# Order of the first loads, of the first projection and of the mask conversion in a fused hybrid decoder layer

### What does this kernel compute?

```python
hn = rms_norm(h, attn_norm_gain[layer])
proj = hn @ w_in[layer]
qa, ka, va, qb, kb, vb = jnp.split(proj, SPLITS, axis=-1)
...
qa = apply_partial_rope(rms_norm(qa, q_norm_a[layer]), cos, sin)
...
oa, _ = banded_attention(qa.reshape(b, s, N_KV_HEADS_A, GROUP_A, HEAD_DIM), ka, va,
                         WINDOW_A - 1, sinks_a[layer].reshape(N_KV_HEADS_A, GROUP_A))
ob = dilated_attention(qb, kb, vb)
mix = jnp.concatenate([oa.reshape(b, s, WIDTH_QA), ob.reshape(b, s, WIDTH_B)], axis=-1)
h = h + mix @ w_out[layer]
hn = rms_norm(h, mlp_norm_gain[layer])
h = h + jnp.square(jax.nn.relu(hn @ w_up[layer])) @ w_down[layer]
```

### Which lines change?

The gain rows, the sinks and the masks are loaded behind x tile 7 and weight piece 5, the masks behind all x tiles. The weight pieces 3 to 5 move ahead in the queue by one or two places. The masks land in two other buffers (the second value buffer of mixer B and the second half of the mixers' output), under a semaphore of their own, and VectorE converts them in two steps in the seventh and eighth chunk after chunk 4; the gains and sinks are prepared in the second one. The first half of chunk 0 runs between the two halves of the transposes of x tile 0, and the second half of chunk 0 between those of tile 1. The idle transposes ahead of the first tile go from 30 to 54, and three sets of 12 are put around the first half of chunk 0.

```diff
-WARM_UP = 30
+WARM_UP, KEEP_WARM = 54, 12
...
-    steps += [("scale", 0), ("scale", 1), ("begin", 0), ("begin", 1)] + turn_x(0) + [("chunk", 0, 0)]
-    steps += [("piece", 0), ("piece", 1), ("squares", 0)] + turn_x(1) + [("chunk", 0, 1), ("squares", 1)]
+    first, rest = turn_x(0)
+    steps += [("scale", 0), ("scale", 1), ("begin", 0), ("begin", 1), first, ("warm",), ("chunk", 0, 0)]
+    steps += [("warm",), ("piece", 0), ("piece", 1), rest, ("warm",), ("squares", 0), turn_x(1)[0], ("chunk", 0, 1)]
+    steps += [turn_x(1)[1], ("squares", 1)]
     steps += turn_x(2) + [("squares", 2), ("x_inv", 0), ("read", 0)]
...
-        if c == 4:
-            steps.append(("constants",))
...
+            g[3].append(("constants",))
             g[4].append(("x_inv", 3))
+            for k, at in enumerate((14, 16)):
+                g[at].append(("masks", k))
...
-        masks_raw = v_b[:].rearrange("p b t n -> p (b t n)")[:, 0:NEAR_W + a_mask.shape[1]]
+        near_raw = v_b[:, 1].rearrange("p t n -> p (t n)")[:, 0:NEAR_W]
+        a_raw = mix[:, 1, 0:a_mask.shape[1]]
...
             load_x(3)
+            load_w(3)
             load_x(4)
             load_x(5)
-            load_w(3)
+            load_w(4)
+            load_x(6)
+            load_x(7)
+            load_w(5)
             for g, row in enumerate(head_gains):
                 sp.dma_start(gains[:, g, :], row.to_broadcast([P, HD])).then_inc(const_landed, 16)
             sp.dma_start(neg_sink[:], sinks.to_broadcast([P, HEADS_A])).then_inc(const_landed, 16)
-            sp.dma_start(masks_raw[:, 0:NEAR_W], near_mask).then_inc(const_landed, 16)
-            sp.dma_start(masks_raw[:, NEAR_W:], a_mask).then_inc(const_landed, 16)
-            load_x(6)
-            load_w(4)
-            load_x(7)
-            load_w(5)
             for j in range(8, TILES):
                 load_x(j)
-            sp.dma_start(own_rows[:], own_mask).then_inc(const_landed, 16)
+            sp.dma_start(near_raw, near_mask).then_inc(masks_landed, 16)
+            sp.dma_start(a_raw, a_mask).then_inc(masks_landed, 16)
+            sp.dma_start(own_rows[:], own_mask).then_inc(masks_landed, 16)
...
-                dve.wait_ge(const_landed, 16 * 7)
-                nc.vector.tensor_copy(near[:], masks_raw[:, 0:NEAR_W])
-                nc.vector.tensor_copy(a_rows[:], masks_raw[:, NEAR_W:])
+                dve.wait_ge(const_landed, 16 * 5)
...
+            def masks(k):
+
+                dve.wait_ge(masks_landed, 16 * 3)
+                raw_mask, rows = ((near_raw, near), (a_raw, a_rows))[k]
+                nc.vector.tensor_copy(rows[:], raw_mask).then_inc(masks_ready, 1)
...
-                    dve.wait_ge(const_landed, 16 * 8)
+                    dve.wait_ge(masks_ready, 2)
                     dve.wait_ge(consts_ready, 1)
...
+            def keep_warm():
+
+                for _ in range(KEEP_WARM):
+                    nc.tensor.transpose(o_ps[:, 0, 0:P], ident[:], ident[:])
```

More of the change, by code:

```diff
@@ L405, in split_phase @@
         consts_ready = sem("consts_ready")
+        masks_landed, masks_ready = sem("masks_landed"), sem("masks_ready")
         w_landed = [sem(f"w_landed{b}") for b in range(STAGES_1)]
@@ L990, in residual @@
                         .then_inc(hg_ready, 1)
-            does = {"angles": angles, "scale": scale_begun, "begin": begin_piece, "piece": split_piece, "x_inv": x_inverse, "read": read_chunk, "constants": constants, "norm": norm,
+            does = {"angles": angles, "scale": scale_begun, "begin": begin_piece, "piece": split_piece, "x_inv": x_inverse, "read": read_chunk, "constants": constants, "masks": masks, "norm": norm,
                     "turn_qk": turn_qk, "score": least, "turn_p": turn_p, "values": values, "h": residual}
@@ L1140, in first_hidden @@
                             (xT_hi, xT_lo), ROW_TILES[0], 1)
-            does = {"turn_x": turn_x, "chunk": project, "turn_qk": turn_qk, "score": score, "turn_p": turn_p,
+            def keep_warm():
+                for _ in range(KEEP_WARM):
+                    nc.tensor.transpose(o_ps[:, 0, 0:P], ident[:], ident[:])
+            does = {"turn_x": turn_x, "warm": keep_warm, "chunk": project, "turn_qk": turn_qk, "score": score, "turn_p": turn_p,
                     "values": values, "turn_m": turn_m, "out": project_out, "turn_h": turn_h,
```

### Where does the old version spend its time?

The page is one execution under the profiler, slowest core; times in us unless marked ns, Lnnn a source line. Parts: engine busy times, 40 slices in busy tenths (PEclk is TensorE's granted clock), DMA queues, the critical chain, the costliest instruction groups (busy, mean ns, idle before and its releaser), DMA issues. The chain is left out here.

```text
span 520.8 us, 9479 instructions; the slowest of 8 cores (515.1 to 520.8 us)
## 1 busy us (share of the span) xinstructions
PE 493.4 (95%) x3607; PEld 465.4 (89%) x3607; DVE 309.2 (59%) x608; ACT 250.4 (48%) x472; POOL 132.1 (25%) x260
## 2 busy tenths in 40 slices
PE   5959999989999899999998999999999999999996
PEld 5959898989999899989998798898899899899985
DVE  2586658586456773477857645465555555555553
ACT  3756834545336353256654443355454554544450
POOL 2122389681823706335404300000000000000000
PEclk9897999999999999999999999999999999999999
DMA  6665402120002110022220041087656666666622
GB/s 176 190 199 170 182 2 81 35 89 6 37 1 82 41 42 2 1 82 82 82 89 33 6 158 40 20 285 187 194 166 201 182 183 195 181 189 174 195 79 81
DMA packets 17468, 57.57 MB, mean 111 GB/s; under 512 B 2832, under 2 KB 2832, under 8 KB 17424
## 3 DMA queue, kind: packets, MB, share of 16 engines
q1 hardware_dynamic: 17424, 56.97, 35.9%
HBM read 55.92 MB, written 1.05 MB: 109 GB/s over the span
## 5 line engine op out<-in xcount | busy, mean ns | idle before, releaser
L1050 PE MATMUL proj_ps<-w_hi,xT_hi 128*128 128x256 f32 x456 | 134.6, 295 | 2.0 <-DVE w_lo L855 1.6
L1052 PE MATMUL proj_ps<-w_hi,xT_lo 128*128 128x256 f32 x456 | 130.1, 285 | 0.0
L1051 PE MATMUL proj_ps<-w_lo,xT_hi 128*128 128x256 f32 x456 | 130.0, 285 | 0.0
L1264 DVE TENSOR_TENSOR w_lo<-w_stage,w_hi 128x1024 fp32r<-128x1024 f32 x60 | 73.5, 1225 | 31.5 <-ACT w_hi L1241 31.5
L1050 PEld LDWEIGHTS proj_ps<-w_hi,xT_hi 128*128 128x128 f32 x456 | 88.4, 194 | 3.4 <-DVE w_lo L855 2.5
L1051 PEld LDWEIGHTS proj_ps<-w_lo,xT_hi 128*128 128x128 f32 x456 | 88.5, 194 | 0.2
L1052 PEld LDWEIGHTS proj_ps<-w_hi,xT_lo 128*128 128x128 f32 x456 | 88.3, 194 | 0.0
L1241 ACT ACTIVATE w_hi<-w_stage 128x1024 fp32r<-128x1024 f32 x60 | 63.2, 1053 | 30.4 <-PE s_ps L1313 29.3
L1162 PE MATMUL up_ps<-xT_hi,w_hi 128*128 128x256 f32 (+1 forms) x272 | 76.6, 282 | 0.5 <-PEq L344 0.3
L1164 PE MATMUL up_ps<-xT_hi,w_lo 128*128 128x256 f32 (+1 forms) x272 | 76.6, 281 | 0.0
L1163 PE MATMUL up_ps<-xT_lo,w_hi 128*128 128x256 f32 (+1 forms) x272 | 76.5, 281 | 0.0
(11 more groups left out here) (128 smaller groups left out, 914.9 us busy)
## 6 DMA issues: line engine op xcount, KB each, us to landing
w_stage<-w_up_in SPq DMA_DIRECT2D x32, 512.0 KB, 3.7
w_stage<-w_down_in SPq DMA_DIRECT2D x32, 512.0 KB, 4.4
w_stage<-w_in_in SPq DMA_DIRECT2D x16, 512.0 KB, 4.4
probs<-x_in SPq DMA_DIRECT2D x10, 512.0 KB, 7.8
w_stage<-w_out_in SPq DMA_DIRECT2D x8, 512.0 KB, 3.4
w_stage<-w_in_in SPq DMA_DIRECT2D x4, 256.0 KB, 6.5
own_rows<-x_in SPq DMA_DIRECT2D x2, 512.0 KB, 6.2
layer_out<-y SPq DMA_DIRECT2D x4, 256.0 KB, 2.3
```

Of the source, the lines that this page charges most:

```text
L1050: nc.tensor.matmul(out, xT_hi[:, t, k, :], hi[:, :, k, :], start=(k == 0), stop=False)
L1051: nc.tensor.matmul(out, xT_hi[:, t, k, :], lo[:, :, k, :], start=False, stop=False)
L1052: ins = nc.tensor.matmul(out, xT_lo[:, t, k, :], hi[:, :, k, :], start=False, stop=(k == KT - 1))
L1264: nc.vector.tensor_tensor(w_lo[:, slot, :], stage[:, k % STAGES_2, :], w_hi[:, slot, :].bitcast(F32), ALU.subtract).then_inc(w_lo_done, 1)
```

### What were the times without the change?

| | |
|---|---|
| time, median of 3 runs | 523.27 us (lowest 522.56) |
| the profiled execution's own time | 522.6 us |
| its span, slowest core (core 2) | 520.8 us |
| spans of cores 0 to 7 | 520.5, 515.1, 520.8, 518.9, 517.7, 519.8, 517.4, 519.8 us |
| mean granted TensorE clock, core 1 / core 2 | 0.992 / 0.986 |
| TensorE matmul busy | 493.4 us (95%) |
| VectorE / ScalarE / GpSimd busy | 309.2 / 250.4 / 132.1 us |
| TensorE busy from 120 to 500 us | 373.5 of 380 us |

### Faster or slower?

The kernel now needs 0.53% less time.

The changed kernel takes 521.23 us (median; lowest 520.44) where the kernel before takes 524.13 in the same comparison. The ratio is 0.9947, 95% interval [0.9933, 0.9961]: faster by 0.5%, or 2.8 us of 523.3, where 8.8 us were forecast and 511.5 to 518 us was the range. (In some executions the clock of one die's four cores was lower and the time some per cent longer; the ratios leave these out, the medians do not, and the one experiment that had no other kind is read from the spans of its other die.)

What follows compares the result with a forecast made beforehand. The prediction took TensorE to bound the kernel, busy 493.4 of 520.8 us. 6.28 us of wait and 2.3 of slow clock, 8.6 together, with the start at 0, gave 523.3 - 8.6 = 514.7, stated as 514.5 us; range 511.5 to 518.

Steps and rivals of the forecast that it cites:

- the wait and the slow clock behind it: Before and behind x tile 6's transposes: 6.28 us wait and 2.3 us of half-clock loss go, 8.6 on the slowest core.
- The estimate of 24: Load of x tile 6: goes out near 24 us, once tile 3 is squared and turned.
- The way to end slower that the forecast thought strongest: Late tiles 0, 3, 4 and constants: 4 us waits with 2.3 us half-clock stretches come twice, about 527 us; slower 0.04.
- time taken out of the idle stretch: TensorE's idle stretches near the start: time removed reaches the end almost whole, since projections, attention and MLP follow in order.
- the start was called neutral: Up to the first half of chunk 1: 20.2 us against 20.14 before, taken as 0, give or take 1.
- the mask conversions were said to move to gaps: The masks' two conversions go to VectorE gaps around 60 us, where TensorE hardly waits for it; no cost counted.
- the check against core 1: Core 1, before: span 515.1 us less its longest wait of 3.0 also comes to 512, taken as fitting.

Runs made afterwards that it cites:

- the one experiment that had no other kind: The kernel before with GpSimd's scaling of weight pieces 2 to 5 cut to 128 of 1024 columns: 518.1 us against 517.7 for the kernel before.

### Why was the prediction wrong?

The forecast was 514.5 us, a gain of 8.8; the change gained 2.8 (ratio 0.9947). The direction and the two savings were right; what the change costs was not.

**Right: the wait and the slow clock behind it.** The forecast counted 6.28 us of TensorE's wait for x tile 6 and 2.3 us lost to work at the granted 0.50 behind it, 8.6 in sum on the slowest core. Both went: in the changed kernel no wait stands before tile 6 on core 2, and the stretch behind it runs at 1.00. With the costs below taken out (the new loads with the old start, and GpSimd's scaling of four weight pieces cut to an eighth) the kernel took 516.21 us, ratio 0.9861, or 7.3 of the forecast 8.6 us.

That tile 6 came in time was in part luck. The forecast had its load go out near 24 us, take about 8, and land by 33.6. In the changed kernel it goes out at 29.49 on core 2 (SyncE's timeline, with the load of tile 7 in the same line) and lands 3.7 us later, near 33.2: a late issue and a short transfer cancelled.

```profile
29.49 5.70 SPq L580 DMA_DIRECT2D probs<-x_in  x2
```

The estimate of 24 held where the costs below were taken out: there the load goes out at 24.44. The way to end slower that the forecast thought strongest, waits of 4 us for late x tiles or constants, did not come: up to 80 us no wait of TensorE on any core is longer than 2.0 us, and the longest for an x tile is 1.73, for the first one.

**Wrong, and the main cause: time taken out of the idle stretch was said to reach the end almost whole.** The step left out what else had been going on during that wait. GpSimd multiplies each weight piece by the gain, 1.90 us at a time, and the VectorE operations on SBUF data alone that come up meanwhile stand still until it ends. Of the 6.0 us by which the gain fell short (2.8 for 8.8), this hold accounts for 2.5 to 2.8 and the new start for 1.7 to 2.3, by runs with and without them, and the mask conversions for about 1, by the traces alone. The timelines of VectorE and GpSimd on core 2 after:

```profile
17.73 0.69 DVE L877 TENSOR_TENSOR xT_lo<-t_ps,xT_hi 128x512 fp32r<-128x512 f32 x1 [2.18 <-ACT xT_hi L670]
...
24.85 1.76 DVE L870 TENSOR_TENSOR x_tmp<-x_root 128x2 f32<-128x2 f32 x1 [0.60 <-ACT x_root L666]
26.64 0.16 DVE L871 SCALAR_TENSOR_TENSOR x_tm<-x_tmp,x_var 128x2 f32<-128x2 f32 x1
...
31.57 1.77 DVE L872 SCALAR_TENSOR_TENSOR x_inv<-x_tm,x_root 128x2 f32<-128x2 f32 x1
...
41.12 1.78 DVE L871 SCALAR_TENSOR_TENSOR x_tm<-x_tmp,x_var 128x2 f32<-128x2 f32 x1
```

```profile
17.59 1.90 POOL L757 TENSOR_TENSOR w_stage<-w_stage,attn_gains 128x1024 f32<-128x1024 f32 x1 [3.43 <-DMA w_stage<-w_in_in]
24.69 1.90 POOL L757 TENSOR_TENSOR w_stage<-w_stage,attn_gains 128x1024 f32<-128x1024 f32 x1 [5.20 <-DMA w_stage<-w_in_in]
31.43 1.90 POOL L757 TENSOR_TENSOR w_stage<-w_stage,attn_gains 128x1024 f32<-128x1024 f32 x1 [4.84 <-DMA w_stage<-w_in_in]
40.98 1.90 POOL L757 TENSOR_TENSOR w_stage<-w_stage,attn_gains 128x1024 f32<-128x1024 f32 x1 [7.66 <-DMA w_stage<-w_in_in]
```

Three operations on two numbers per partition take 1.76 to 1.78 us instead of 0.16, each ending within 0.05 us of GpSimd's. Right behind them come new waits of TensorE on core 2: 1.91 us before chunk 2, 0.71 before the transposes of x tile 5 and 1.15 before those of tile 7. The kernel before had the same holds, at other places (core 2, VectorE, then GpSimd):

```profile
30.78 1.64 DVE L823 TENSOR_SCALAR squares<-sin 128x88 f32<-128x88 f32 x1
```

```profile
29.60 2.75 POOL L752 TENSOR_TENSOR w_stage<-w_stage,attn_gains 128x1024 f32<-128x1024 f32 x1 [10.53 <-DMA w_stage<-w_in_in]
```

There VectorE lost 1.4 us (1.64 against its usual 0.20) just before TensorE began to wait for tile 6 until 39.93, so it cost nothing. The change took the wait away, and moved the load of weight piece 3 forward, which put its scaling onto the chain from the norm of tiles 0 and 1 to chunk 2. With GpSimd's operation cut to 0.40 us the changed kernel went from 0.9947 to 0.9899 ([0.9933, 0.9961] and [0.9858, 0.9940]), and the new loads without the new start from 0.9914 to 0.9861 ([0.9877, 0.9951] and [0.9831, 0.9891]): 2.5 and 2.8 us. Each pair of intervals overlaps a little, so the size is rough; that the hold is the cause rests on the traces as well. The second pair ran on one chip, and there the executions behind the two ratios lie apart (517.8 to 519.5 us and 515.2 to 516.4). In the kernel before the same cut gained nothing (median span 518.1 against 517.7 us). A rival cause, that the splits and squares of the x tiles on ScalarE and VectorE can go no faster, would have kept TensorE's waits for them; on core 2 they fell from 5.3 us to 1.8.

The Trainium skill, SBUF — State Buffer, section "Who interferes with whom", says that a VectorE instruction with two inputs in SBUF contends with a GpSimd instruction that reads SBUF. Whichever of two such instructions issues first, it says, keeps the shared ports for its whole length, and the other is blocked. The trace agrees: 1.76 us instead of 0.16, with GpSimd first. It says too that a VectorE instruction with at most one input in SBUF, outside the modes that use two ports, does not contend with GpSimd. The split at 17.73, which reads PSUM and one SBUF tile, indeed ran in its usual 0.69 us while GpSimd was at work.

**Wrong: the start was called neutral.** The sum added TensorE's own work up to chunk 1 (84 instructions at 0.115 us) and got 20.2 us for the begin of that chunk; measured was 22.57 on core 2, and 21.9 against 20.1 in the mean of the cores. It left out that a half tile, once turned, must go through ScalarE (0.60 us) and VectorE (0.69) before TensorE can use it. With both halves turned first these splits ran beside other turns; with half a chunk between them TensorE waits 1.06 or 1.07 us before the second half of tile 2 on each of the eight cores, and the sets of idle transposes fill other such gaps without moving anything forward. By itself the new start made the kernel before 2.3 us slower, 1.0044 [1.0030, 1.0059], though it raised the mean granted clock (0.995 against 0.988). Without the three sets the changed kernel came to 0.9943 [0.9923, 0.9963], so their share of the cost stays open. The first tile's arrival differs too, 11.49 against 10.17 us on core 2; the cores of other runs with the same start had it at 9.3 to 10.8, so that part is not put down to the change.

**Wrong by about 1 us: the mask conversions were said to move to gaps where TensorE hardly waits.** On core 2 the transposes of the query rows before the first scores, TensorE's timeline, first before and then after:

```profile
73.21 0.38 PE L1062 MATMUL t_ps<-ident,own_rows 128*128 128x128 f32 x2
76.31 0.44 PE L1062 MATMUL t_ps<-ident,own_rows 128*128 128x128 f32 x2
```

```profile
71.01 0.38 PE L1071 MATMUL t_ps<-ident,own_rows 128*128 128x128 f32 x2
75.08 0.44 PE L1071 MATMUL t_ps<-ident,own_rows 128*128 128x128 f32 x2 [0.82 <-DVE v_b L896]
```

The lead of 2.20 us shrinks to 1.23 there. All eight cores wait 0.82 to 0.89 us at this place after the change, and none more than 0.23 before it. Two delays end together (core 2 after, VectorE, then GpSimd):

```profile
73.95 0.63 DVE L910 CAST a_mask_rows<-mix 128x896 bf16<-128x896 f32 x1
74.70 0.35 DVE L896 TENSOR_SCALAR v_b<-proj_ps,x_inv 128x128 f32<-128x128 f32 x1
```

```profile
74.00 0.76 POOL L797 TENSOR_TENSOR own_rows<-own_rows,mix 128x64 f32<-128x64 f32 x1
74.71 0.31 POOL L798 TENSOR_TENSOR own_rows<-own_rows,mix 128x64 f32<-128x64 f32 x1
```

VectorE's two conversions (0.68 and 0.63 us, at 71.55 and 73.95) stand in its queue ahead of the values that it reads out of TensorE's accumulator, ready at 75.05. They also hold GpSimd, which prepares these query rows: its operation at 74.00 takes 0.76 us instead of 0.32, and four before it take 2.57 instead of 2.04, so the rows are ready only at 75.02. Moving the conversions in VectorE's queue alone would thus leave most of the wait. This is read from the traces and was not tried by itself.

**Wrong: the check against core 1.** The forecast subtracted core 1's longest wait, 3.0 us, from its span of 515.1 and took the result, 512, to confirm its time. That wait was the one for the first tile; the wait for tile 6 was 1.12 us, as the timeline of TensorE on core 1 before shows:

```profile
9.78 0.66 PE L1011 MATMUL t_ps<-ident,probs 128*128 128x128 f32 x4 [3.00 <-DMA probs<-x_in]
...
35.85 1.09 PE L1011 MATMUL t_ps<-ident,probs 128*128 128x128 f32 x8 [1.12 <-DMA probs<-x_in]
```

Core 1 was the warning: little could be gained there, and in the profiled execution after the change it takes 518.5 us.

On core 2 the terms add up: 6.28 and about 2.1 saved; 2.4 at the start, 1.5 before chunk 2 (1.91 against 0.37 before), 0.9 around tile 5, 1.15 before tile 7 and 1.0 at the masks paid. That leaves 1.4; its span fell by 1.5.

### What carries over to other kernels?

Before the removal of a long wait is counted as a gain, look at what the other engines do during it: small holds and split latencies that end inside the wait are free, and come onto the path when it goes. A core on which the wait is already short shows, in the trace of before, roughly how much can be had, if its waits are told apart by what they wait for. When work is interleaved to start earlier, the path to sum is the chain through all engines, not the work of the busiest one.

### What did the runs show of the hardware that I had not expected?

A VectorE operation on 128x2 numbers took 1.76 us instead of 0.16, because GpSimd was in a 1.90 us operation on other data. In the kernel before the effect also went the other way: GpSimd's operation at 29.60 us took 2.75 instead of 1.90 while VectorE was splitting a weight piece (29.38 to 30.59), and in the changed kernel an operation of 0.32 us took 0.76 beside VectorE's conversion of a mask.
